# One decoder step on one core: 28 cache copies moved from SyncE's DMA queue to ScalarE's, and one VectorE product moved up

## The chip, the core and the metric

The kernel runs on one core of a Trainium2 chip. Five engines work side by side, each through its own list of instructions: TensorE (PE; PEld is its weight load), VectorE (DVE), ScalarE (ACT), GpSimd (POOL) and SyncE (SP), which here only issues DMAs. DMAs issued by SP, ACT and POOL go into three queues, and the same 16 DMA engines carry all of them. The metric is the device time of one execution in microseconds (us); lower is better.

## The reference, cut to what matters

One inference step of a small decoder: 256 prompt positions and 32 sample positions (8 sequences of 4), width 1024, two layers. Layer 0 mixes tokens with a recurrent branch and sliding-window attention, layer 1 with three groups of dilated attention; after each mixer stands a mixture of 64 experts with one shared expert. The step also returns the key/value caches moved on by 4 positions:

```python
for g in range(N_DIL):
    win, dil = DIL_WINDOWS[g], DIL_RATES[g]
    q, k, v = proj[:, :, g, 0], proj[:, :, g, 1], proj[:, :, g, 2]
    ...
        kv_buf = past[g]
        n_past = kv_buf.shape[1]
        k_all = jnp.concatenate([kv_buf[:, :, 0].astype(k.dtype), k], axis=1)
        v_all = jnp.concatenate([kv_buf[:, :, 1].astype(v.dtype), v], axis=1)
        o, lse = strided_window_decode(q[:, :, :, None], k_all, v_all, n_past, win, dil, slopes)
        new.append(jnp.stack([k_all[:, T:], v_all[:, T:]], axis=2))
...
def moe_ffn(x, w_router, router_bias, w_gate, w_up, w_down, ws_gate, ws_up, ws_down):
    ...
    shared = (jax.nn.silu(xf @ ws_gate) * (xf @ ws_up)) @ ws_down
    return (routed + shared.astype(F32)).astype(x.dtype).reshape(B, T, D)
```

All but the last 4 rows of each new sample cache are old rows, 4 places further up. There are 8 sequences and four caches: `swa` (128 rows), `dil1` (128), `dil2` (512) and `dil3` (1024).

## The kernel before

**Order of the work.** It is written by hand for each engine, in the order of time: layer 0's mixer, its post-norm (norm 0), the experts of layer 0, norm 1 ("layer 0's last norm"), layer 1's mixer, norm 2, the experts of layer 1, norm 3. Engines meet at semaphores only.

**Weights.** They stream through a ring of four SBUF slots. `load(layer, m, parts)` on SP waits until the reads of slot m % 4 are done and issues the DMAs of load m; PE's `wait_slot` waits until load m has landed. In layer 1, loads 0 to 5 are six column blocks of `w_in_odd` (3072 KB each, as 128 x 8 pieces of 3072 bytes), issued in the order 2, 3, 0, 1, 4, 5; loads 6 to 9 hold the old cache rows for the decode part (`dec`). Behind load 1, SP also issues the table `c_prompt` (576 KB), for which VectorE waits as `s_dp`.

**Layer 1's mixer on PE** (`od_stage_pe`) is a list of items, `OD_ITEMS`: first one value item (done within the norm, by `od_first_item`), then six query/key items on load 0, the value items on loads 1 and 2, six query/key items on load 3, six on load 4, six on load 5, with attention steps between. Item n goes into PSUM bank 2 + n % 2 and starts when item n - 2 has been copied out: ACT copies the even items, DVE the odd ones (`od_items_copy`), each in its own list.

**The copies.** The old cache rows go from HBM to HBM, one DMA for each sequence and cache, by `shift(kind, rows)`, with kind 0 to 3 for swa, dil1, dil2, dil3. All 32 are issued by SP, between its loads: four of dil3 in layer 0's mixer, four at the head of layer 0's experts, dil1, swa and four of dil2 in layer 1's mixer, four of dil2 at the head of layer 1's experts. Nothing waits for a copy except the end of the program, by `s_copy`.

**The shared expert.** Its hidden units come in two halves j. PE makes gate and up (`moe_shared_pe`), ACT the silu, DVE the product (`moe_shared_dve`), and PE multiplies by `ws_down` (`moe_shared_down_pe`), where it waits for the product of each half:

```python
for j in range(2):
    pe.wait_ge(s_sh, 2 * L + j + 1)
    tokens(0, (j,))
```

Then PE gathers the tokens of the first experts (`gather_pe`), for which DVE must have written the first selection matrix (`moe_first_slots_dve`).

**POOL** writes new cache rows and states to HBM, from its own queue. In layer 0 it stores four recurrent states (L2575); ACT's `first_part` waits for them (`s_sout`) before it writes over that memory.

Of the kernel before, what the change touches and what calls it, by code (L numbers as in the profile page):

```python
# [26 lines left out]
P = 128  # L27
# [5 lines left out]
NB, TS = 8, 4  # L33
# [25 lines left out]
WIN = (P, 512, 1024)  # L59
# [127 lines left out]
def build(nc, a, o):  # L187

    ctx = ExitStack()
    with ctx:  # L190
# [1186 lines left out]
        def moe_pos_dve(v, L):  # L1377
            M, ch = MO, route_chain[L]
            sm, sel, pos = M["cnt"], selb, M["pos"]
            counts, own, lead, ends = M["counts"], M["own"], M["lead"], M["ends"]  # L1380
            ch(v.memset(counts[:, 0:1], 0.0))
            v.wait_ge(s_ps, 2 * L + 1)
            ch(v.tensor_copy(counts[:, 1:1 + NE], ps[:, 3, 0:NE]))
            ch(v.tensor_tensor_scan(own, counts[:, 0:NE], starts, 0.0, ALU.add, ALU.max))
            ch(v.tensor_tensor(lead, own, starts, ALU.subtract))
            ch(v.tensor_tensor(ends, lead, counts[:, 1:1 + NE], ALU.add))
            ch(v.tensor_reduce(sm[:, 6:7], ends, AX.X, ALU.max))
            ch(v.tensor_scalar(sm[:, 7:8], sm[:, 6:7], float(CAP), None, ALU.is_le))
            ch(v.scalar_tensor_tensor(out=M["tab"], in0=slots_wide, scalar=sm[:, 7:8], in1=slots_narrow, op0=ALU.mult,
                                      op1=ALU.add))  # L1390
            ch(v.scalar_tensor_tensor(out=M["lead_sel"], in0=lead.unsqueeze(1).broadcast_to([P, 3, NE]), scalar=sm[:, 7:8],
                                      in1=sel, op0=ALU.mult, op1=ALU.mult))
            v.wait_ge(s_ps, 2 * L + 2)

            ch(v.scalar_tensor_tensor(out=pos, in0=ps[:, 2, 0:3 * NE].rearrange("p (t e) -> p t e", t=3), scalar=1.0,
                                      in1=sel, op0=ALU.add, op1=ALU.mult))
            ch(v.scalar_tensor_tensor(out=pos, in0=pos, scalar=-1.0, in1=M["lead_sel"], op0=ALU.add, op1=ALU.add))
            ch(v.tensor_copy(pos[NSA:2 * NSA, 2, :], pos[0:NSA, 2, :]))
            v.sem_inc(s_pos, 1)
# [46 lines left out]
        def moe_shared_dve(v, L, j):  # L1446
                v.wait_ge(s_sact, 2 * L + j + 1)
                v.wait_ge(s_sgu, 4 * L + 2 * j + 2)
                v.tensor_tensor(MO["sh"][:, j, :], MO["shg"][:, j, :], ps[:, 6 + j, 0:NT], ALU.mult).then_inc(s_sh, 1)
# [578 lines left out]
        def od_stage_act(act):  # L2028
            exps, copy, turned = odd_prompt_act(act)

            def start():
                exps(0)
                exps(1)

            def pause(n):
                if n % 2 == 0:
                    copy(n)
                    copy(n + 1)
                    if n:
                        turned(n // 2 - 1)  # L2040
                elif n < 15:
                    exps(n + 1)
                    exps(n + 2)
                else:
                    od_dec_exps(act, 0)

            od_items_copy(act, lambda dst, src: act.activation(dst, src, ACT.Copy), 0, start, pause)
            turned(7)
# [306 lines left out]
                      lambda h: ((h % 4) * 2 + h // 4) * HD)  # L2355
        N_OUT = {"l0": 0}

        @block.sync
        def _(sp):
            def load(layer, m, parts):  # L2360
# [3 lines left out]
                    sp.wait_ge(s_free[layer][slot_of(m)], n)  # L2364
                for dst, src in parts:
                    sp.dma_start(dst, src).then_inc(s_ring[layer][slot_of(m)], 16)

            def shift(kind, rows):

                name, w = (("swa", P), ("dil1", WIN[0]), ("dil2", WIN[1]), ("dil3", WIN[2]))[kind]  # L2370
                dst, src = o[f"{name}_kv_sample"], a[f"cache_{name}_kv"]
                for b in rows:
                    sp.dma_start(dst[0, b, 0:w - TS].rearrange("k a h d -> k (a h d)"),
                                 src[0, b, TS:w].rearrange("k a h d -> k (a h d)")).then_inc(s_copy, 16)

            def rows8(w):
                return w.rearrange("(p c) n -> p c n", c=NC)
# [94 lines left out]
                return parts  # L2472
            load(0, 3, out_even(0))
            load(0, 4, out_even(1))
            shift(3, range(4))
            load(0, 5, glu(slot_of(5), a["w_sh_gate"][0], a["w_sh_up"][0], a["w_sh_down"][0]))
            gain_bias(0, a["ln1_g"][0], a["ln1_b"][0])
            expert(0, 0, 0, True)
            shift(3, (4, 5))
            sp.wait_ge(s_otc, 2)  # L2480
            sp.wait_ge(s_mix[0], 8)
            router(0)
            expert(0, 0, 1, True)
            expert(0, 0, 2, True)
            gain_bias(1, a["ln2_g"][0], a["ln2_b"][0])
            shift(3, (6, 7))
            expert(0, 0, 3, True)
            more = more_experts(0)

# [10 lines left out]
            dec = a["dec"]  # L2500
            for m in range(6, 10):
                load(1, m, [(ring[:, slot_of(m), :], dec[0][:, (m - 6) * SLOT:(m - 5) * SLOT])])
                if m == 6:
                    shift(1, range(NB))
                elif m == 7:
                    shift(0, range(NB))
                    shift(2, (0, 1))
                elif m == 8:
                    shift(2, (2, 3))

            def w_out_odd(j):
                sp.dma_start(w_out[j], a["w_out_odd"][0, j * P:(j + 1) * P, :]).then_inc(s_w1, 16)
# [38 lines left out]
            expert(1, 0, 1, True)  # L2551
            expert(1, 0, 2, True)
            gain_bias(3, a["ln2_g"][1], a["ln2_b"][1])
            shift(2, range(4, NB))
            expert(1, 0, 3, True)
            more_experts(1)
            for t in range(3):
# [57 lines left out]
        @block.scalar  # L2615
        def _(act):
            st = EV["st_in"]
            for dst, src in ((st[0:24, :], a["state_lru_conv"][0].rearrange("b k n -> (b k) n")),
                             (st[24:32, :], a["state_lru_h"][0]), (st[32:36, :], a["conv_w"][0]),
                             (st[36:37, :], a["conv_b"]), (st[37:38, :], a["b_rgate"]), (st[38:39, :], a["b_igate"]),  # L2620
                             (st[39:40, :], a["lru_lambda"])):
                act.dma_start(dst, src).then_inc(s_ev_par, 16)
            copy = lambda dst, src: act.activation(dst, src, ACT.Copy)
            xt_copy(act, copy, 0, 0)
            ev_softplus_act(act)
            for k in range(6):
                ev_tile_act(act, k)
            ev_kvt_act(act)
            prompt_act(act, even, ev_dec_act(act))
            ev_lru_end_act(act)  # L2630
            ln_act(act, 0)
            for L in range(2):
                moe_act_head(act, L)
                moe_pairs_act(act, L)
                ln_act(act, 2 * L + 1)
                if L == 0:
                    od_stage_act(act)
                    od_dec_act(act)
                    ln_act(act, 2)

        @block.vector
        def _(v):
            v.memset(warm, 0.0).then_inc(s_pad, 1)
            v.memset(x_tok[:, 2, :], 0.0).then_inc(s_pad, 1)
            v.memset(stats[:, :, EPS_COL:EPS_COL + 1], EPS)
            xt_copy(v, v.tensor_copy, 0, 1)
            ev_prepare_dve(v)
            v.wait_ge(s_ident, 16)
            v.wait_ge(s_const, 32)
            for q in range(2):  # L2650
                v.tensor_copy(turn_b[:, q, 0:2, 6:P + 6], ident.unsqueeze(1).broadcast_to([P, 2, P])).then_inc(s_const, 1)
                v.tensor_copy(turn_b[:, q, 2, 6:NSA + 6], ident[:, 0:NSA]).then_inc(s_const, 1)
                v.tensor_copy(turn_b[:, q, 2, P + 6 - NSA:P + 6], ident[:, 0:NSA]).then_inc(s_const, 1)
            conv, scan_input, scan, gated = ev_lru_dve(v)
            ev_dec_qz(None, v)

            v.wait_ge(s_small, 64)
            ch = lru["chain"]
            ch(v.tensor_scalar(EV["sink"][:, NH:2 * NH], EV["sink"][:, 0:NH], -1.0, None, ALU.mult))
            ch(v.tensor_tensor(EV["sink"][:, 2 * NH:3 * NH], EV["sink"][:, 0:NH], row_head, ALU.mult))  # L2660
            ch(v.tensor_reduce(EV["sink"][:, 24:25], EV["sink"][:, 2 * NH:3 * NH], AX.X, ALU.add))
            prompt_dve(v, even, ev_dec_dve(v, conv, scan_input))
            ev_lru_end_dve(v, scan_input, scan, gated)
            logits_prepare(v)
            ln_dve(v, 0)
            for L in range(2):
                moe_rest_dve(v, L)
                moe_route_dve(v, L)
                moe_shared_dve(v, L, 0)
                moe_pos_dve(v, L)  # L2670
                moe_first_slots_dve(v, L)
                moe_shared_dve(v, L, 1)
                moe_passes_dve(v, L)
                moe_gates_dve(v, L)
                moe_rows_dve(v, L)
                moe_pairs_dve(v, L)
                ln_dve(v, 2 * L + 1)
                if L == 0:
                    od_stage_dve(v)
                    od_dec_dve(v)  # L2680
                    ln_dve(v, 2)
# [72 lines left out]
```

## Time and profile before

| | |
|---|---|
| median of 3 runs | 1503.39 us (1501.2 to 1504.23) |
| the profiled execution's own time | 1494.75 us |
| its span | 1492.9 us |
| PE busy | 1441.5 us, 97% of the span |
| DVE, ACT, POOL busy | 397.3, 385.1, 272.5 us |
| moved by DMA | 540.64 MB, mean 362 GB/s |
| SP's queue | 536.68 MB, 89.9% of what 16 engines can hold |
| ACT's queue | 0.08 MB |
| mean granted PE clock | 0.989 |

PE is at work almost all the time, so what makes PE wait lengthens the run. The DMA engines are nearly full on average; how full they are at a given place is told by the stretches below. Times in the rows are us from the span's start.

### The profile page before, as it was taken

How to read it: one execution, taken by the hardware profiler on the slowest of the kernel's cores; microseconds unless marked ns; L12 is line 12 of the kernel's file. 1: busy time of each engine (PE TensorE's matmuls, PEld its weight loads, DVE VectorE, ACT ScalarE, POOL GpSimd, SP SyncE). 2: the span in 40 equal slices, each digit the busy share in tenths (PEclk: the TensorE clock that was granted, in tenths of full speed). 3: DMA queues.
4: the chain of work that ended last, by engine and by line, in shares of the span. 5: the costliest groups of instructions: out<-in, count | busy, mean ns of one | idle time of the engine just before them, and what ended most of it. 6: DMA issues, size and time to landing. Idle time of an engine off the chain costs nothing.

```text
span 1492.9 us, 21046 instructions
## 1 busy us (share of the span) xinstructions
PE 1441.5 (97%) x7682; PEld 756.3 (51%) x7682; DVE 397.3 (27%) x1217; ACT 385.1 (26%) x806; POOL 272.5 (18%) x529
## 2 busy tenths in 40 slices
PE   9889899999999999999999999889999999999996
PEld 7554645355353553536667764644444453534532
DVE  3636711211112112123023223631212112121124
ACT  1243222222222222223012231312222222222223
POOL 0000124124042240100020120034041240412100
PEclk9999999999999999999999999999999999999998
DMA  9998999999999999987259596999999999999991
GB/s 323 328 317 297 378 405 418 421 394 429 396 397 428 392 430 394 394 366 292 85 225 327 210 384 280 396 355 424 428 423 416 393 430 396 400 422 392 428 395 75
DMA packets 62386, 540.64 MB, mean 362 GB/s; under 512 B 8005, under 2 KB 11973, under 8 KB 26756
## 3 DMA queue, kind: packets, MB, share of 16 engines
q1 hardware_dynamic: 60608, 536.68, 89.9%
q0 software_dynamic: 1664, 3.26, 0.7%
q8 instruction: 30, 0.49, 0.1%
q14 instruction: 16, 0.13, 0.0%
q10 hardware_dynamic: 68, 0.08, 0.0%
HBM read 535.56 MB, written 59.58 MB: 399 GB/s over the span
## 4 chain that ended last, share of the span: by engine, by line
PE 88%; DVE 6%; ACT 2%; DMA 2%; issue 1%; POOL 0%; SPq 0%; DVEq 0%
PE ps L1569 29%; PE ps L1591 15%; PE ps L1607 9%; PE ps L1535 8%; PE ps L1937 6%; PE ps L599 3%; PE ps L1896 3%; PE ps L1599 2%; PE ps L1552 2%; PE ps L2093 1%; PE ps L2259 1%; DMA arena<-in_w_out_odd 1%; PE ps L346 1%; PE ps L1577 1%; DMA out_lru_conv_sample<-arena 1%
## 5 line engine op out<-in xcount | busy, mean ns | idle before, releaser
L1569 PE MATMUL ps<-ring,xT 128*64 128x512 f32 x2048 | 450.4, 592 | 0.0
L1569 PEld LDWEIGHTS ps<-ring,xT 128*64 128x64 f32 x2048 | 147.5, 137 | 291.2 <-issue 291.2
L1591 PE MATMUL ps<-ring,arena 128*64 128x512 f32 x1024 | 233.8, 598 | 1.3 <-ACT arena L1685 1.3
L1607 PE MATMUL ps<-yy,pgt 128*128 128x512 f32 x496 | 141.9, 415 | 0.0
L1513 POOL TENSOR_TENSOR pm<-arena 128x1152 fp32r<-128x1152 bf16 x14 | 33.1, 2366 | 593.7 <-PE ps L1552 593.7
L1507 POOL TENSOR_SCALAR arena<-arena 128x64 bf16<-128x64 f32 x336 | 139.3, 444 | 2.8 <-POOLq L1503 2.8
L1763 DVE TENSOR_TENSOR yy<-arena,yy 128x512 fp32r<-128x512 f32 x124 | 80.2, 689 | 221.7 <-ACT yy L1697 221.7
L1692 ACT ACTIVATE arena<-ps 128x512 f32<-128x512 f32 x124 | 74.0, 597 | 226.7 <-PE ps L1591 226.7
L1591 PEld LDWEIGHTS ps<-ring,arena 128*64 128x64 f32 x1024 | 67.9, 136 | 113.4 <-issue 110.2
L1535 PE MATMUL ps<-pm,xp 128*128 128x384 f32 x640 | 119.1, 340 | 0.8 <-PE ps L1310 0.8
L1770 DVE SCALAR_TENSOR_TENSOR arena<-arena,ps 128x256 f32<-128x256 f32 x64 | 30.8, 481 | 325.5 <-ACT arena L1701 325.5
L1535 PEld LDWEIGHTS ps<-pm,xp 128*128 128x128 f32 x640 | 109.9, 188 | 5.8 <-issue 2.4
L1701 ACT ACTIVATE arena<-ps 128x256 f32<-128x256 f32 x64 | 24.7, 385 | 337.6 <-PE ps L1569 337.6
L1607 PEld LDWEIGHTS ps<-yy,pgt 128*128 128x128 f32 x496 | 84.9, 188 | 37.8 <-issue 25.5
L1937 PE MATMUL ps<-xT,ring 128*128 128x288 f32 x384 | 96.1, 407 | 0.9 <-PE ps L1945 0.5
L1681 ACT ACTIVATE xT<-ps 128x384 f32<-128x384 f32 x128 | 63.0, 492 | 120.3 <-PE ps L1535 120.3
L1744 DVE CAST pgt<-ps 128x256 fp32r<-128x256 f32 x64 | 27.2, 425 | 242.7 <-PE ps L1552 242.7
L1937 PEld LDWEIGHTS ps<-xT,ring 128*128 128x128 f32 x384 | 71.8, 190 | 21.1 <-issue 1.3
L1697 ACT ACTIVATE yy<-arena 128x512 fp32r<-128x512 f32 x124 | 70.6, 620 | 0.0
L599 PE MATMUL ps<-xT,ring 128*128 128x288 f32 x224 | 58.0, 410 | 0.0
L2606 POOL DMA_DIRECT2D out_dil_kv_prompt<-arena x12 | 8.2, 686 | 233.7 <-DVE arena L1999 200.7
L599 PEld LDWEIGHTS ps<-xT,ring 128*128 128x128 f32 x224 | 41.2, 190 | 10.0
(334 smaller groups left out, 1203.9 us busy)
## 6 DMA issues: line engine op xcount, KB each, us to landing
ring<-in_w_exp SPq DMA_DIRECT2D x128, 2048.0 KB, 12.2
ring<-in_w_exp SPq DMA_DIRECT2D x128, 1024.0 KB, 10.2
out_dil_kv_sample<-in_cache_dil_kv SPq DMA_DIRECT2D x8, 4080.0 KB, 34.7
ring<-in_dec SPq DMA_DIRECT2D x7, 3072.0 KB, 13.7
ring<-in_w_in_odd SPq DMA_DIRECT2D x6, 3072.0 KB, 14.4
out_dil_kv_sample<-in_cache_dil_kv SPq DMA_DIRECT2D x8, 2032.0 KB, 24.9
out_dil_kv_sample<-in_cache_dil_kv SPq DMA_DIRECT2D x8, 496.0 KB, 25.5
ring<-in_w_in_even SPq DMA_DIRECT2D x1, 3072.0 KB, 17.1
```

The lines of the kernel that those rows point to most:

```text
L599: ins = pe.matmul(ps[:, 4 + k % 2, 0:NT], w[:, c, k * P - 768 * m:(k + 1) * P - 768 * m], xT[:, c, 0:NT], start=c == 0, stop=c == NC - 1)
L1507: ins = pool.tensor_scalar(eo[:, k, t, window(e):window(e) + CAP], slots, cur[:, t, e:e + 1], None, ALU.is_equal)
L1535: ins = pe.matmul(ps[:, TOK_A + c % 2, 0:2 * REGION], xp[:, tile, c * P:(c + 1) * P], pm[:, tile // 2, :], start=tile == 0, stop=tile == 4)
L1569: ins = pe.matmul(ps[64 * u:64 * u + CAP, WORK, :], xT[:, c, first:first + CAP], w[:, c], start=c == 0, stop=c == NC - 1)
L1591: ins = pe.matmul(ps[64 * u:64 * u + CAP, TOK_A + hf, :], MO["hT"][:, j, 64 * u:64 * u + CAP], w[:, j, hf * BANK:(hf + 1) * BANK], start=j ...
L1607: pe.matmul(ps[:, 2 * t + hf, :], pgt[:, q % 2, t * P:(t + 1) * P], yy[:, part, hf * BANK:(hf + 1) * BANK], start=False, stop=False)
L1681: act.activation(xT[:, c, :], ps[:, TOK_A + c % 2, 0:2 * REGION], ACT.Copy).then_inc(s_xg[L], 1)
L1692: act.activation(MO["y"][:, hf * BANK:(hf + 1) * BANK], ps[:, TOK_A + hf, :], ACT.Copy).then_inc(s_yb[L], 1)
L1697: act.activation(yy[:, 0, half], MO["y"][:, half], ACT.Copy).then_inc(s_yb[L], 1)
L1763: v.tensor_tensor(yy[:, 1, half], MO["y"][:, half], full(yy[:, 0, half]), ALU.subtract).then_inc(s_yc[L], 1)
L1896: ins = pe.matmul(ps[:, item_bank(n), 0:384], xT[:, c, t * P:(t + 1) * P], w[:, c, 384 * (quarter % 2):384 * (quarter % 2) + 384], start=c ...
L1937: ins = pe.matmul(ps[:, bank, 0:NT], w[:, c, b_ * P:(b_ + 1) * P], xT[:, c, 0:NT], start=c == 0, stop=c == NC - 1)
```

## The change

The copies' helper becomes a function of the engine that issues. SP keeps the first four dil3 copies; the other 28 (four of dil3, then eight each of swa, dil1, dil2) are issued by ACT in one go, after the code of norm 1 and ahead of its work in layer 1's mixer. On DVE the product of the second half of the shared expert's units moves ahead of the first selection matrix, in both layers.

```diff
+        def shift(eng, kind, rows):
+
+            name, w = (("swa", P), ("dil1", WIN[0]), ("dil2", WIN[1]), ("dil3", WIN[2]))[kind]
+            dst, src = o[f"{name}_kv_sample"], a[f"cache_{name}_kv"]
+            for b in rows:
+                eng.dma_start(dst[0, b, 0:w - TS].rearrange("k a h d -> k (a h d)"),
+                             src[0, b, TS:w].rearrange("k a h d -> k (a h d)")).then_inc(s_copy, 16)
...
-            shift(3, range(4))
+            shift(sp, 3, range(4))
             load(0, 5, glu(slot_of(5), a["w_sh_gate"][0], a["w_sh_up"][0], a["w_sh_down"][0]))
             gain_bias(0, a["ln1_g"][0], a["ln1_b"][0])
             expert(0, 0, 0, True)
-            shift(3, (4, 5))
...
-            shift(3, (6, 7))
...
             for m in range(6, 10):
                 load(1, m, [(ring[:, slot_of(m), :], dec[0][:, (m - 6) * SLOT:(m - 5) * SLOT])])
-                if m == 6:
-                    shift(1, range(NB))
-                elif m == 7:
-                    shift(0, range(NB))
-                    shift(2, (0, 1))
-                elif m == 8:
-                    shift(2, (2, 3))
...
-            shift(2, range(4, NB))
...
                 ln_act(act, 2 * L + 1)
                 if L == 0:
+                    shift(act, 3, range(4, NB))
+                    for kind in range(3):
+                        shift(act, kind, range(NB))
                     od_stage_act(act)
...
                 moe_pos_dve(v, L)
+                moe_shared_dve(v, L, 1)
                 moe_first_slots_dve(v, L)
-                moe_shared_dve(v, L, 1)
                 moe_passes_dve(v, L)
```

On ACT, at the end of norm 1 (L443 writes the turned tokens that layer 1 reads) and the first items of layer 1's mixer (L2047, the copies of even items out of PSUM), the difference is this:

```order
 L443 ACTIVATE xT<-ps 128x4x128 x2
 L443 ACTIVATE xT<-ps 128x4x32 x2
+L2363 DMA out_dil3_kv_sample<-in_cache_dil3_kv 64x16320 x4
+L2363 DMA out_swa_kv_sample<-in_cache_swa_kv 16x1984 x8
+L2363 DMA out_dil1_kv_sample<-in_cache_dil1_kv 16x7936 x8
+L2363 DMA out_dil2_kv_sample<-in_cache_dil2_kv 32x16256 x8
 L2047 ACTIVATE arena<-ps 128x384
 L2047 ACTIVATE arena<-ps 128x288 x3
```

The 28 issues stand between the last turned tokens and ACT's first item; the shapes are rows x 4-byte elements.

On SP, from layer 1's weight loads 0 and 1 to the decode loads, there stood before:

```order
L2366 DMA ring<-in_w_in_odd 128x8x768 x2
L2495 DMA gb<-in_c_prompt 128x1152
L2366 DMA ring<-in_w_in_odd 128x8x768 x2
L2366 DMA ring<-in_dec 128x6144
L2373 DMA out_dil1_kv_sample<-in_cache_dil1_kv 16x7936 x8
L2366 DMA ring<-in_dec 128x6144
L2373 DMA out_swa_kv_sample<-in_cache_swa_kv 16x1984 x8
L2373 DMA out_dil2_kv_sample<-in_cache_dil2_kv 32x16256 x2
L2366 DMA ring<-in_dec 128x6144
L2373 DMA out_dil2_kv_sample<-in_cache_dil2_kv 32x16256 x2
```

At the same place stands now:

```order
L2374 DMA ring<-in_w_in_odd 128x8x768 x2
L2493 DMA gb<-in_c_prompt 128x1152
L2374 DMA ring<-in_w_in_odd 128x8x768 x2
L2374 DMA ring<-in_dec 128x6144 x4
L2506 DMA arena<-in_dec 128x1024
```

SP's loads keep their order and lose the copies between them.

On DVE, at the head of each layer's experts (L1397 and L1398 end the positions, L1407 and L1413 write the first selection matrix, L1449 is the shared product), the difference is, in both layers:

```order
 L1397 SCALAR_TENSOR_TENSOR arena<-arena 128x192
 L1398 COPY arena<-arena 32x64
+L1449 TENSOR_TENSOR mixT<-mixT,ps 128x288
 L1407 TENSOR_SCALAR pm_50<-arena 128x64 x12
 L1413 SCALAR_TENSOR_TENSOR pm_50<-arena,pm_50 128x64 x12
 L1417 CAST arena<-pm_50 128x1152
-L1449 TENSOR_TENSOR mixT<-mixT,ps 128x288
 L1424 TENSOR_SCALAR arena<-arena 128x64
```

The product moves ahead of 25 instructions that write the selection matrix and its narrow copy.

## Rows read from the trace of the kernel before

**Rows 1.** Stretches of layer 1's mixer: us, engines' busy time, PEclk, DMA share, GB/s
```profile
698.00:718.00 20.00, 19.80 (x82) 15.19 (x80) 1.37 (x3) 0.99 (x3) 0.00 (x0) 1.00 0.05 18
718.00:762.00 44.00, 42.97 (x185) 24.00 (x185) 2.78 (x5) 2.70 (x6) 3.87 (x6) 1.00 0.23 81
762.00:792.00 30.00, 29.37 (x152) 22.42 (x145) 10.73 (x23) 6.86 (x14) 3.75 (x6) 1.00 0.98 374
```

**Rows 2.** Order of time, PE: layer 1's query/key items on load 0, values, load 4
```profile
694.36 23.44 PE L1937 MATMUL ps<-xT,ring 128*128 128x288 f32 x96
...
718.13 4.11 PE L1896 MATMUL ps<-ring,xT 128*128 128x384 f32 x12 [0.33 <-PE ps L1937]
...
792.82 4.05 PE L1937 MATMUL ps<-xT,ring 128*128 128x288 f32 x16
```

**Rows 3.** Order of time, ACT's first item and SP's issues in the same stretch
```profile
694.55 0.49 ACT L2047 ACTIVATE arena<-ps 128x384 f32<-128x384 f32 x1 [0.56 <-PE ps L1896]
...
692.25 0.36 SPq L2495 DMA_DIRECT2D gb<-in_c_prompt  x1
...
717.92 0.55 SPq L2366 DMA_DIRECT2D ring<-in_w_in_odd  x1
```

**Rows 4.** Issues by line: duration in ns, min/median/max, first and last start
```profile
L2373 SPq DMA_DIRECT2D out_dil_kv_sample<-in_cache_dil_kv x24: 510/591/627, 39.1 to 949.4; - x24
...
L2622 ACTq DMA_DIRECT2D arena<-in_conv_b x1: 274/274/274, 2.1 to 2.1; - x1
```

**Rows 5.** DMA totals of 48:100, 834:848, 783:794 and 696:701, in this order
```profile
DMA packets 533, 17.45 MB, mean 336 GB/s; under 512 B 79, under 2 KB 79, under 8 KB 198
...
DMA packets 114, 4.21 MB, mean 301 GB/s; under 512 B 48, under 2 KB 48, under 8 KB 48
...
DMA packets 266, 4.10 MB, mean 372 GB/s; under 512 B 131, under 2 KB 131, under 8 KB 136
...
DMA packets 345, 1.18 MB, mean 235 GB/s; under 512 B 32, under 2 KB 32, under 8 KB 343
```

**Rows 6.** SP's queue q1 and POOL's q0, first in 770:774, then in 777:783
```profile
q1 hardware_dynamic: 268, 0.82, 54.6%
q0 software_dynamic: 251, 0.77, 47.9%
...
q1 hardware_dynamic: 105, 2.53, 98.0%
q0 software_dynamic: 64, 0.13, 5.6%
```

**Rows 7.** POOL's queue in 752:783 (packets, MB, share of 16 engines)
```profile
q0 software_dynamic: 724, 1.87, 16.1%
```

**Rows 8.** SP's early issues, in order of time
```profile
4.11 3.46 SPq L2445 DMA_DIRECT2D square<-in_c_square  x1
```

**Rows 9.** Head of layer 0's experts, in order of time: ACT's wait, then PE and DVE
```profile
144.07 1.06 ACT L425 ACTIVATE xp<-x_tok 128x1024 fp32r<-128x1024 f32 x1 [1.66 <-DMA out_lru_conv_sample<-arena]
...
168.84 4.04 PE L1286 MATMUL ps<-xT,ring 128*128 128x288 f32 x16
177.25 1.98 PE L1298 MATMUL ps<-ring,mixT 128*128 128x512 f32 x4 [2.08 <-DVE mixT L1449]
183.84 0.59 PE L1535 MATMUL ps<-pm,xp 128*128 128x384 f32 x2 [0.41 <-PE ps L1310]
...
171.09 2.04 DVE L1407 TENSOR_SCALAR pm<-arena 128x64 fp32r<-128x64 f32 x12
175.76 0.76 DVE L1417 CAST arena<-pm 128x1152 bf16<-128x1152 f32 x1
176.74 0.45 DVE L1449 TENSOR_TENSOR mixT<-mixT,ps 128x288 f32<-128x288 f32 x1 [0.22 <-DVE arena L1417]
```

**Rows 10.** Head of layer 1's experts: PE in order of time, then a stretch
```profile
974.08 3.07 PE L1298 MATMUL ps<-ring,mixT 128*128 128x512 f32 x4 [2.09 <-DVE mixT L1449]
...
974.80:978.20 3.40, 3.40 (x12) 0.65 (x11) 2.87 (x13) 0.00 (x0) 0.00 (x0) 0.51 1.00 344
```

More of the change, by code:

```diff
@@ L2366, in load @@
                     sp.dma_start(dst, src).then_inc(s_ring[layer][slot_of(m)], 16)
[L2368 to L2374, printed above, removed]
             def rows8(w):
```

## The prediction

> **What bounds the kernel now.** I read the stretches of layer 1's mixer first, because 28 copies move there, then PE in order of time, then the DMA queues. PE is the bound: from 694 to 792 it runs item after item, busy 42.97 of 44 us between 718 and 762 [rows 1]. The reader is to see the DMA share beside it: 0.05 from 698 to 718 and 0.23 from 718 to 762, so this is the emptiest place in the program; from 762 it is 0.98, with SP's own copies among the traffic [rows 1]. PE needs three loads in turn: load 0 from 694.36, load 1 for the values at 718.13, load 4 at 792.82 [rows 2]. In layer 1's mixer each weight load is waited for by the item that uses it, so a load that comes late lengthens the run.
>
> **The change, part by part.** *ACT's issues.* ACT is free at 693.99 (its first item starts at 694.55 after 0.56 us of idling) [rows 3]; the 28 issues stand there. The same DMA costs SP 591 ns, and a small load cost ACT 274 ns [rows 4]; so they hold ACT between 7.7 and 16.5 us. I take the upper end, since it is the same transfer. Behind them waits the copy of item 0, and for it PE's item 2: PE would reach that at 698.26 (694.36 plus a sixth of 23.44), and gets it at 694.0 + 16.5 + 0.6. So PE loses 12.8 us (4.0 at the low end). This counts only if nothing later makes PE wait longer.
>
> *The transfers.* 28 copies are 4 x 4080 + 8 x (124 + 496 + 2032) KB = 38.4 MB. The dil3 and dil2 copies, 33.4 MB, go in pieces of 65 KB (a row of 16320 or 16256 elements); where almost only such copies ran, 336 and 301 GB/s were moved, where dil1's pieces ran 372 [rows 5]. So they take 99 to 111 us, and swa and dil1 (5.1 MB) 14 us.
>
> *Who shares with them.* When ACT starts, load 1 and c_prompt are still on their way: 345 packets, 1.18 MB, move from 696 to 701 [rows 5], about 21 per DMA engine, of which c_prompt (128 rows) is 8 and load 1 thus 13. How two queues share an engine is seen where POOL's stores met SP's. From 770 to 774 SP sent 268 packets of 3.1 KB and POOL 251: one for one. From 777 to 783 SP's packets were 24 KB, and POOL's fell to 64 in 6 us, while SP sent 105 [rows 6]. By bytes POOL should have kept its 0.19 MB per us; it got 0.02. So the engines take turns by packet, whatever its size. A load in packets of 3072 bytes next to copies of 65 KB then gets one packet for each copy's piece.
>
> At 301 to 336 GB/s over 16 engines a piece of 65 KB takes 3.1 to 3.5 us. Load 1's last 13 packets then take some 43 us and land near 739 instead of 698, where PE wants them at 718.13 [rows 2]: 20 us lost, and the 12.8 us of ACT's issues are inside them. Load 4 is issued near 718 plus what PE has lost by then, behind c_prompt in SP's queue [rows 3]; it has 1024 packets, 64 per engine, and the copies have only 16 + 8 + 8 + 16 = 48 pieces per engine, so it cannot be through before the last copy. What must move until it lands: the copies (113 to 125 us), load 1's rest, c_prompt and load 4 (4.3 MB at 374 GB/s, 11.5 us [rows 1]) and POOL's stores of about 1.9 MB (16.1% of 31 us, 5 us [rows 7]). That is 129 to 141 us. A transfer starts about 1.5 us after its issue (an estimate: 696, where load 1 still fills the engines, is the first that can be shared), so from 695.5 load 4 lands at 824 to 837, and PE, which wanted it at 792.82, is 31 to 44 us late. I take **37 us**. PE's wait there is what remains, about 17 us, after the 20 us at load 1. Behind load 4 all copies are done: load 5, 3.1 MB, needs 8 us at 374 GB/s and is wanted six items later, over 23 us [rows 2], so nothing more is lost.
>
> *The clock.* After 2.09 us of waiting the granted clock stood at 0.51, the lower level (1.2 GHz), from 974.8 to 978.2 [rows 10]; 3.4 us at half speed lose **1.7 us**. I add it once, after the last long wait. The earlier waits' share lies inside the wait for load 4.
>
> *What leaves layer 0.* The copies issued there kept POOL's small stores from landing, and ACT waited 1.66 us for them [rows 9]. ACT's wait goes, but DVE's work on the next tile limits the gain: I take **0.7 us** (between 0 and 1.66). The expert loads that follow those copies hold up nobody in layer 0's loop, where PE is busy without a gap; the same holds for the four dil2 copies at layer 1's experts. They are worth nothing there.
>
> *The shared product.* In layer 0, PE waits 2.08 us for it, since DVE writes the selection matrix first (171.09 to 176.5, then the product at 176.74) [rows 9]. Moved up, it can run when PE's last gate and up product is done, at 172.88; PE is then still on the first half until 175.17, so the whole 2.08 us go. DVE idles from 171.1 to 172.9 and then does the product, so the selection matrix ends some 2.4 us later, near 178, while PE's gather (at 183.84 before, so near 181.8) is its first reader: hidden by PE's matmuls of the second half, and if that cover went it would cost those 2.4 us. In layer 1 the wait is 2.09 us, and the half-speed stretch behind it goes too, another 1.7 us [rows 10]. Sum **5.9 us**.
>
> **Sum.** 37 + 1.7 - 0.7 - 5.9 = +32.1 us. The profiled execution's own time of 1494.75 us becomes 1526.9; its span is 1.85 us shorter than that time. The median of the runs stands 8.64 us above the profiled time, so I forecast 1503.39 + 32.1 = **1535.5 us**, with 1529 to 1543 from the bounds of load 4's landing.
>
> **Rivals.** *B, the loads are not starved.* If an engine gave a small-packet queue many packets a turn, load 1's 13 packets would go in one or two turns and load 4 would land before 792. Only ACT's issues remain: 4.0 to 12.8, + 1.7 - 6.6, so -0.9 to +7.9 us: 1502.5 to 1511.3. The one-for-one counts speak against it; for it speaks that no row shows SP's and ACT's queues against each other under load. The Trainium skill, page "DMA: Bandwidth & Descriptors", section "Queues, rings and completion order", says that an engine drains a whole packet, typically of 9 to 17 descriptors, from one ring before it goes to the next. By that rule, if each piece is one descriptor, load 1's rest is one or two turns, and B would hold; the counts in rows 6 do not show such turns.
>
> *C, faster.* As B, but ACT's issues cost less than any row shows. The turning point is 0.26 us each: 28 x 0.26 = 7.2, less the 3.7 us that PE has in hand, + 1.7 or 0 for the clock, - 6.6, about -3 without the clock's fall. At 0.1 us each nothing is lost: 1496.8 us. ACT's 274 ns were single rows of 2 KB, the copies are larger; against it.
>
> *D, ACT's queue fills.* SP's seventh issue of the program was held for 3.46 us with large loads ahead of it [rows 8]. If ACT could have only some 17 copies under way, its last issue would wait for the dil3 copies, near 750; PE's item 2 would start 52 us late: +52 + 1.7 - 6.6 = +47, 1550 us. Against it: the copies make 48 pieces per engine, a single load of `w_in_odd` makes 64.
>
> **How the numbers follow.** Mine 0.66, B 0.20, C 0.07, D 0.07. Two tenths of a per cent, 3 us, is about what a measurement of this kernel tells from no change. B lies mostly above +3 us: 0.14 slower, 0.06 the same. With C that makes faster 0.07, the same 0.06, slower 0.87. The range 1508 to 1544 holds mine and B's upper half and leaves out C, D and B's lower half.
>
> **What would show it.** On PE: a wait near 718 of about 20 us and one ahead of L1937 near 813 of about 17 us, with load 1's and load 4's DMAs as releaser; the first copy of ACT's items 10 to 17 us late; DMA share near 1 from 696 to about 830; PE's wait at L1298 gone in both layers. Wrong if load 4's issue to landing stays under 30 us, if PE's first wait ends with ACT (B), or if ACT's issues last 50 us (D).

## The result, and the profile of the changed kernel

The change makes the kernel slower: 1524.51 us median of 4 runs (1524.22 to 1527.56) against 1502.43 us for before (1501.2 to 1504.23, 4 runs), a ratio of 1.016 (95% interval 1.0136 to 1.0184). The forecast was 1535.5 us with a range of 1508 to 1544. The profiled execution took 1524.76 us (span 1522.9) against 1494.75 (1492.9): profile against profile the change costs 30.0 us of span, where the prediction's sum said 32.1.

PE in order of time, at the places of [rows 2] (start, us, line and tiles; in brackets the idle time ahead and what ended it):

```profile
693.57 4.04 PE L1937 MATMUL ps<-xT,ring 128*128 128x288 f32 x16
713.02 22.40 PE L1937 MATMUL ps<-xT,ring 128*128 128x288 f32 x80 [15.41 <-ACT arena L2047]
735.72 5.40 PE L1896 MATMUL ps<-ring,xT 128*128 128x384 f32 x16 [0.30 <-PE ps L1937]
...
823.75 6.12 PE L1937 MATMUL ps<-xT,ring 128*128 128x288 f32 x16 [13.17 <-DMA ring<-in_w_in_odd]
```

The run of 96 matmuls that took 23.44 us without a break is torn after its first 16: PE waits 15.41 us for a copy by ACT. The values on load 1 (735.72) wait for no DMA, since PE comes to them late. Load 4's first item stands at 823.75 in place of 792.82, after 13.17 us for the load's DMA. ACT in order of time shows what held PE the first time, in place of [rows 3]:

```profile
692.93 2.57 ACTq L2363 DMA_DIRECT2D out_dil_kv_sample<-in_cache_dil_kv  x4
695.53 5.10 ACTq L2363 DMA_DIRECT2D out_swa_kv_sample<-in_cache_swa_kv  x8
700.66 11.77 ACTq L2363 DMA_DIRECT2D out_dil_kv_sample<-in_cache_dil_kv  x16
712.48 0.49 ACT L2047 ACTIVATE arena<-ps 128x384 f32<-128x384 f32 x1 [19.27 <-issue]
```

The 28 issues hold ACT from 692.93 to 712.48, 19.55 us or 0.70 us each, and the copy of item 0 comes right behind them. The stretches of [rows 1] read now (us, busy time of PE, PEld, DVE, ACT, POOL, then granted clock, DMA share, GB/s):

```profile
698.00:718.00 20.00, 4.98 (x11) 3.51 (x12) 0.11 (x1) 0.49 (x1) 0.00 (x0) 0.59 0.96 332
718.00:762.00 44.00, 43.05 (x153) 28.45 (x152) 2.59 (x5) 2.70 (x6) 0.00 (x0) 0.99 1.00 338
762.00:792.00 30.00, 29.27 (x162) 17.82 (x162) 6.51 (x15) 4.96 (x10) 7.60 (x12) 1.00 1.02 348
```

The place that was empty (DMA share 0.05 and 0.23) is full from end to end. Who gets the engines there is seen in the queues (packets, MB, share of 16 engines; q1 is SP's, q10 ACT's, q0 POOL's), first in 696:697, then in 697:698, 700:704 and 780:800:

```profile
q1 hardware_dynamic: 127, 0.41, 104.2%
...
q10 hardware_dynamic: 16, 1.04, 241.7%
q1 hardware_dynamic: 5, 0.02, 5.3%
...
q10 hardware_dynamic: 16, 1.04, 69.0%
q1 hardware_dynamic: 16, 0.07, 5.4%
...
q10 hardware_dynamic: 142, 6.18, 89.4%
q1 hardware_dynamic: 141, 0.43, 6.7%
q0 software_dynamic: 142, 0.25, 3.3%
```

Up to 697 SP's loads have the engines alone. From then on one packet of SP moves for each piece of a copy: 16 of 4.4 KB on average beside 16 of 65 KB in 4 us, and from 780 to 800 all three queues move the same number, 141 or 142, while the bytes are 6.18, 0.43 and 0.25 MB. The DMA issues (KB each, us from issue to landing) say what that does to SP's loads: `c_prompt` took 8.9 us before, and load 1, issued at 678.33 before and at 677.54 now, took 20.9. In order `c_prompt` and load 1 now, then load 1 before:

```profile
gb<-in_c_prompt SPq DMA_DIRECT2D x1, 576.0 KB, 52.4
...
ring<-in_w_in_odd SPq DMA_DIRECT2D x1, 3072.0 KB, 41.7
...
ring<-in_w_in_odd SPq DMA_DIRECT2D x1, 3072.0 KB, 20.9
```

So load 1 lands at 719.2 in place of 699.2, 20 us later, and ahead of PE's late arrival at 735.72.

Load 4 is issued at 735.54, and of the loads in 690:900 it is the one with the longest way, 88.1 us (10.7 before), so it lands at 823.6:

```profile
DMA to landing us min/median/max: 9.8/41.1/88.1
```

The granted clock around both waits (columns as above):

```profile
701.50:713.00 11.50, 0.00 (x0) 0.00 (x0) 0.00 (x0) 0.49 (x1) 0.00 (x0) 0.50 1.13 383
713.00:718.60 5.60, 5.58 (x12) 3.97 (x13) 0.00 (x0) 0.00 (x0) 0.00 (x0) 0.50 0.82 269
...
814.00:823.70 9.70, 0.00 (x0) 0.00 (x0) 0.00 (x0) 0.00 (x0) 0.00 (x0) 0.51 0.92 337
823.70:827.80 4.10, 4.05 (x9) 2.94 (x10) 0.00 (x0) 0.00 (x0) 0.00 (x0) 0.50 1.03 416
```

The clock stood at its lower level (1.2 GHz) in the idle time and for some us of work behind it. The price is read from the items: 80 matmuls took 22.40 us where 80 of the 96 of [rows 2] take 19.53 (+2.9), and 16 took 6.12 where [rows 2] have 4.05 (+2.1).

Last, the shared product: DVE and PE at the head of layer 0's experts, and PE at the head of layer 1's, in place of [rows 9, 10]:

```profile
173.98 0.45 DVE L1449 TENSOR_TENSOR mixT<-mixT,ps 128x288 f32<-128x288 f32 x1 [2.05 <-PE ps L1286]
...
176.09 1.98 PE L1298 MATMUL ps<-ring,mixT 128*128 128x512 f32 x4
...
1005.41 1.98 PE L1298 MATMUL ps<-ring,mixT 128*128 128x512 f32 x4
```

PE waits for the product in neither layer, and layer 1's four matmuls take 1.98 us in place of 3.07. The next group behind them was slow too; before, then now:

```profile
977.07 1.08 PE L1304 MATMUL ps<-ring,mixT 128*32 128x256 f32 x8
...
1007.32 0.64 PE L1304 MATMUL ps<-ring,mixT 128*32 128x256 f32 x8
```

**The account.** From item 0 to load 4's first item before needs 98.46 us (694.36 to 792.82) and the change 130.18 (693.57 to 823.75): +31.7. The half-speed item adds 2.1, item 0 itself stands 0.8 earlier, and layer 1's shared product gives back 2.09 of wait and 1.6 of slow matmuls (1.09 on the first four, 0.5 behind them): 31.7 + 2.1 - 0.8 - 3.7 = +29.3, where the spans differ by 30.0. The remaining 0.7 us are not traced to a place.

### The profile page after: what moved, and what is told of

It reads as the page before. It is cut to its first block, busy times and chain, and to the rows that moved or that the text cites. A ratio compares the mean times of both kernels' runs of the same rounds, so it can differ in the third digit from the quotient of the medians.

```text
span 1522.9 us, 21046 instructions
## 1 busy us (share of the span) xinstructions
PE 1446.2 (95%) x7682; PEld 759.2 (50%) x7682; DVE 397.2 (26%) x1217; ACT 384.5 (25%) x806; POOL 271.7 (18%) x529
## 4 chain that ended last, share of the span: by engine, by line
PE 86%; DVE 7%; ACT 2%; issue 1%; DMA 1%; ACTq 1%; another core or an unknown queue 1%; POOL 0%; SPq 0%; DVEq 0%; POOLq 0%
PE ps L1569 29%; PE ps L1591 15%; PE ps L1607 8%; PE ps L1535 7%; PE ps L1937 6%; PE ps L599 3%; PE ps L1896 3%; PE ps L1599 2%; PE ps L1552 2%; DMA arena<-in_w_out_odd 1%; ACTq L2363 1%; PE ps L2259 1%; PE ps L346 1%; PE ps L1577 1%; PE ps L2093 1%
## 5 line engine op out<-in xcount | busy, mean ns | idle before, releaser
L1763 DVE TENSOR_TENSOR yy<-arena,yy 128x512 fp32r<-128x512 f32 x124 | 80.3, 689 | 221.6 <-ACT yy L1697 221.6
L1937 PE MATMUL ps<-xT,ring 128*128 128x288 f32 x384 | 101.2, 422 | 29.5 <-ACT arena L2047 15.6
L1535 PE MATMUL ps<-pm,xp 128*128 128x384 f32 x640 | 119.2, 340 | 0.9 <-PE ps L1310 0.9
L1535 PEld LDWEIGHTS ps<-pm,xp 128*128 128x128 f32 x640 | 110.2, 188 | 5.7 <-issue 2.5
L1937 PEld LDWEIGHTS ps<-xT,ring 128*128 128x128 f32 x384 | 74.7, 198 | 52.0 <-ACT arena L2047 16.3
L599 PE MATMUL ps<-xT,ring 128*128 128x288 f32 x224 | 61.2, 427 | 0.0
L599 PEld LDWEIGHTS ps<-xT,ring 128*128 128x128 f32 x224 | 43.1, 198 | 11.0
```

What stands on the lines that cost most here:

```text
L599: ins = pe.matmul(ps[:, 4 + k % 2, 0:NT], w[:, c, k * P - 768 * m:(k + 1) * P - 768 * m], xT[:, c, 0:NT], start=c == 0, stop=c == NC - 1)
L1535: ins = pe.matmul(ps[:, TOK_A + c % 2, 0:2 * REGION], xp[:, tile, c * P:(c + 1) * P], pm[:, tile // 2, :], start=tile == 0, stop=tile == 4)
L1763: v.tensor_tensor(yy[:, 1, half], MO["y"][:, half], full(yy[:, 0, half]), ALU.subtract).then_inc(s_yc[L], 1)
L1937: ins = pe.matmul(ps[:, bank, 0:NT], w[:, c, b_ * P:(b_ + 1) * P], xT[:, c, 0:NT], start=c == 0, stop=c == NC - 1)
```

## The experiments

Theory T is the prediction's: the loss is made by ACT's issues ahead of item 0 and by the copies' pieces taking turns with a load's small packets, and the copies otherwise cost nothing. Runs one to four and five to eight were taken together, the last by itself, each beside runs of before on the same chip.

**Before again** (`e1_before_again`), with no edit: how far the profile and the median of before lie apart by chance.

> The kernel before, unchanged, timed against itself and profiled anew. The profiled execution of before lay 8.6 us under its timed runs, that of the change 0.3 us under its own. Theory M (the one profile of before was a quick execution): the new profile and the timed runs agree at 1501 to 1504 us, and PE's clock stretches or one wait make up some 8 us against the first profile. Rival N (profiling itself quickens before): the new profile is near 1495 us again, its timed runs near 1502. The ratio is 1.000 by both.

Measured: 1498.21 us median (1494.8 to 1504.28, 12 runs), 1497.61 for before (1494.72 to 1503.68, 23 runs), ratio 1.0007 (0.999 to 1.0024); the span of its profile is 1493.5. One kernel spreads over 9 us, and its profiled execution (1495.35) stood near the low end again, 2.9 us under its median. Neither theory came out whole: M expected the profile at the median, N a median near 1502. In later runs the profile lies above its median (1494.25 against 1492.45 for the shared product alone, 1494.25 against 1491.08 with both cures). So an offset of 8.64 us between a profile and a median of three runs is spread, not a constant that a changed kernel inherits.

**The shared product alone** (`e2_shared_alone`), in before:

```diff
                 moe_pos_dve(v, L)
+                moe_shared_dve(v, L, 1)
                 moe_first_slots_dve(v, L)
-                moe_shared_dve(v, L, 1)
```

> Before, with only the product of the second half of the shared units moved ahead of the first selection matrix. My step: PE's waits of 2.08 and 2.09 us at the second half go, and layer 1's half-speed stretch with 1.7 us: -5.9 us, ratio 0.996. Rival: the later selection matrix holds PE's gather, and nothing is won (ratio 1.000), with a wait of some 2 us at L1535 in place of that at L1298.

Measured: 1492.45 us (1490.05 to 1499.03, 12 runs), ratio 0.9964 (0.9948 to 0.9981): 5.2 us between the medians, for 5.9 forecast. PE waits for the product in neither layer, in order of time in layer 0 and layer 1:

```profile
178.47 1.98 PE L1298 MATMUL ps<-ring,mixT 128*128 128x512 f32 x4
...
973.80 1.98 PE L1298 MATMUL ps<-ring,mixT 128*128 128x512 f32 x4
```

The rival fell: PE's gather at L1535 does not wait for the later matrix. This part of the change is a gain, and the copies' part costs some 5 us more than the whole change shows.

**The issues spread** (`e3_spread`): the change, with the 28 issues behind ACT's first three copied items.

```diff
+            def behind(n):
+                for _ in range({0: 8, 2: 10, 4: 10}.get(n, 0)):
+                    kind, b = copies.pop(0)
+                    shift(act, kind, (b,))
...
-                    shift(act, 3, range(4, NB))
-                    for kind in range(3):
-                        shift(act, kind, range(NB))
```

> The change, with ACT's 28 issues put behind its first three items of layer 1's mixer (8, 10 and 10), so that no item's copy stands behind them. Theory T (engines take turns by packet, load 4 lands when the copies end): PE's wait of 15.4 us at item 2 goes, but PE then reaches load 4 some 18 us earlier and waits there about 30 us instead of 13.2; the time stays within 6 us of the changed kernel's (1518 to 1525 us). Rival S (the waits add up): 15.4 us and the 3 us of half speed behind them are won, 1506 us.

Measured: 1525.74 us (1521.69 to 1531.49, 4 runs), ratio 1.0191 (1.016 to 1.0222), within the 6 us of the change that T had allowed and just above its 1518 to 1525. PE in order of time:

```profile
693.17 23.44 PE L1937 MATMUL ps<-xT,ring 128*128 128x288 f32 x96
...
820.58 5.78 PE L1937 MATMUL ps<-xT,ring 128*128 128x288 f32 x16 [28.80 <-DMA ring<-in_w_in_odd]
```

ACT's hold is gone, the 96 matmuls run through in 23.44 us again, and nothing is won, so rival S fell: the wait of 15.4 us turns up at load 4, which takes 103.7 us from its issue at 716.74. What sets the time is when load 4 lands (820.4 here, 823.6 in the change); the hold only decides where PE waits for it.

**Weights in blocks** (`e4_blocks`): the change, with the weights of layer 1's mixer stored as six blocks, so that a load is 128 packets of 24 KB and not 1024 of 3 KB. ACT's issues stay together.

```diff
+            def odd_block(m):
+                return [(ring[:, slot_of(m), :], a["w_in_odd"][0, m].rearrange("(p c) n -> p (c n)", c=NC))]
...
-                load(1, m, in_cols(a["w_in_odd"][0], m, 6 * 768))
+                load(1, m, odd_block(m))
```

> The change, with the weights of layer 1's input projection stored in HBM as six blocks, so that loads 0 to 5 move the same bytes in 128 packets of 24 KB instead of 1024 of 3 KB. Copies and issues as in the change. Theory T (turns by packet): load 4 needs 8 turns per DMA engine instead of 64, lands within 25 us of its issue, PE's wait of 13.2 us and the 2 us of half speed behind it go: 1509 us; ACT's hold of 15 us stays. Rival U (the engines are simply full, and share by bytes): load 4 lands as late as in the change, 1524 us.

Measured: 1511.45 us (1507.58 to 1514.36, 4 runs), ratio 1.009 (1.0061 to 1.0118). Load 4, issued at 733.24, lands after 20.2 us with the copies still on their way, and PE, in order of time, waits for ACT alone:

```profile
710.50 22.62 PE L1937 MATMUL ps<-xT,ring 128*128 128x288 f32 x80 [14.83 <-ACT arena L2047]
...
808.12 4.05 PE L1937 MATMUL ps<-xT,ring 128*128 128x288 f32 x16
```

In 740:744, its queues (packets, MB, share of 16 engines):

```profile
q10 hardware_dynamic: 17, 1.04, 64.5%
q1 hardware_dynamic: 17, 0.42, 26.4%
```

One for one again, but SP's packet now carries 24 KB. The same bytes beside the same copies land in 20 us instead of 88: packets, not bytes, are what the engines share out, and rival U fell.

**Both cures** (`e5_spread_blocks`): the edits of the two runs above together.

> The change with both cures at once: ScalarE's issues 8, 10 and 10 behind its first three copied items, and the weights of layer 1's mixer stored as six blocks, so that a load is 128 packets of 24 KB. Theory T (the loss is two waits, ACT's hold at item 2 and load 4's late landing, and nothing else): both go, with the half-speed stretches behind them. From the blocks' run, 13.8 us above before, 14.8 us of hold and about 3 us of clock go: some 4 us faster than before, a ratio of 0.997 (0.994 to 1.000), with no wait of PE over 1 us between 694 and 800. Rival V (the copies beside the first items also slow PE's own work or delay the later loads): PE's items or a load between 720 and 860 still wait, and the ratio stays above 1.003.

Measured: 1491.08 us (1488.73 to 1497.74, 10 runs), before 1500.26 (1492.59 to 1506.38, 25 runs), ratio 0.9947 (0.9928 to 0.9967). All 28 copies are in ACT's queue; load 4 lands after 35.1 us, early enough, and PE has no wait above 0.5 us from 690 to 860. From 762 to 800 the stretch (columns as above) has PE busy throughout beside DMA engines that are full:

```profile
762.00:800.00 38.00, 37.37 (x212) 28.37 (x205) 11.60 (x25) 8.96 (x18) 3.74 (x6) 1.00 1.01 394
```

Rival V fell, and the time lies within T's range, near its lower end: the ratio is that of the shared product alone, within the intervals.

**Fewer copies** (`e6_fewer_copies`): issues spread, weights as they were, but the eight dil2 copies back in SP's queue at their old places, so that ACT issues 21.8 MB in place of 38.4.

```diff
+            copies = [(3, b) for b in range(4, NB)] + [(kind, b) for kind in range(2) for b in range(NB)]
+                for _ in range({0: 6, 2: 7, 4: 7}.get(n, 0)):
...
+                if m == 7:
+                    shift(sp, 2, (0, 1))
+                elif m == 8:
+                    shift(sp, 2, (2, 3))
...
+            shift(sp, 2, range(4, NB))
```

> The change with ScalarE issuing 20 of the copies only (dil3, swa and dil1, 21.8 MB), 6, 7 and 7 behind its first three copied items; the 8 copies of dil2 stay in SyncE's queue at the places where they were before. The weights keep their small packets. Theory T (a load of small packets lands when the copies end, so only the copies' amount decides): 21.8 MB at 320 GB/s take 68 us, so the copies end near 765; load 4 has its 3.1 MB through some 10 us later, before PE wants it near 792: no wait, and what is left is the shared product, -5 to -6 us: a ratio of 0.9965 (0.994 to 0.999). Rival W (a load is late because two queues share at all, whatever the copies' amount): load 4 lands after 792 still, with some 20 us of wait in place of 28.8, a ratio of about 1.013.

Measured: 1491.57 us (1489.98 to 1496.54, 8 runs), ratio 0.9951 (0.9929 to 0.9973). Load 4 needs 58.7 us from 716.76 and lands at 775.4, as T had worked out (some 10 us after 765), 16 us before PE asks for it without a wait:

```profile
791.62 4.05 PE L1937 MATMUL ps<-xT,ring 128*128 128x288 f32 x16
```

A load that takes 48 us longer than before (58.7 against 10.7) costs nothing as long as it lands before its item; rival W fell.

**The change again** (`e7_change_again`), beside the last two and the next.

> The change itself once more, beside the others on one chip. The first comparison gave 1.016 (1.0136 to 1.0184); the waits add up to +33.0 us at the end of layer 1's mixer and the shared product gives some 3 back in layer 1, so 1.018 to 1.021 if before's runs lie near 1497 us as they did on the second chip; 1.016 if near 1502.

Measured: 1525.28 us (1521.46 to 1527.51, 4 runs), ratio 1.0167 (1.0138 to 1.0196), with the two waits at 15.31 and 11.91 us. It repeats the first comparison; the upper forecast, 1.018 or more, was for a before near 1497 us.

**Shared product and blocks** (`e8_shared_and_blocks`): before with the edits of the second and the fourth run; all copies stay with SP.

> The kernel before with the shared product moved up and the weights of layer 1's mixer stored as six blocks; all copies stay in SyncE's queue. Theory T: before, no item of the mixer waits for a load, so the blocks are worth nothing and the run repeats the shared product alone: a ratio of 0.9965 (0.995 to 0.998). Rival X (the loads of before are near the edge too, and larger packets also free the transfers behind them): 0.990 to 0.994. Rival Y (packets of 24 KB push back POOL's small stores, and what waits for those comes late): above 0.998.

Measured: 1494.96 us (1490.71 to 1500.79, 12 runs), ratio 0.9961 (0.9943 to 0.998). The blocks are worth nothing measurable where the copies stay in the loads' own queue, as T said: load 4 takes 10.2 us, for 10.7 before. Rivals X and Y fell.

**Smaller pieces** (`e9_small_pieces`): the change with the dil3 and dil2 copies cut into pieces of 8.2 KB.

```diff
+                    n = 2040 if kind == 3 else 2032
+                    cut = lambda x: x.rearrange("k a h d -> (k a h d)").rearrange("(q r n) -> r q n", q=8, n=n)
+                    eng.dma_start(cut(dst[0, b, 0:w - TS]), cut(src[0, b, TS:w])).then_inc(s_copy, 16)
```

> The change with the dil3 and dil2 copies cut into pieces of 8.2 KB (2040 and 2032 elements, 256 per DMA engine in place of 32), issued where the change issues them; the loads keep their packets of 3 KB. If the engines take turns by packet whatever its size (theory T), a load's packet now stands behind 8.2 KB and not behind 65 KB: 64 turns of 0.40 + 0.15 us make some 35 us, so load 4 lands near 772, before PE wants it near 808. ScalarE's hold of 15 us at item 2 stays with its 3 us of half clock: the same as the run with six blocks, a ratio of 1.009 (1.006 to 1.012). If the engines shared by bytes or by queue instead, or a load simply had to wait for the copies issued before it, load 4 would land after the copies as in the change (87 to 88 us after its issue), PE would wait 12 to 13 us there, and the ratio would be 1.017 again. If small pieces are dearer to move, the copies last longer, and c_prompt's landing (52 us in the change) does not come down.

Measured: 1579.52 us (1576.55 to 1582.24, 4 runs), before 1503.07 (1495.57 to 1504.38, 7 runs), ratio 1.0538 (1.0492 to 1.0584). The expected time was missed by far, and by a cause that no theory had named for this run. ACT's issues in order of time: the fourth dil3 copy, then the swa and the dil1 copies:

```profile
693.17 11.93 ACTq L2366 DMA_DIRECT2D out_dil_kv_sample<-in_cache_dil_kv  x1
...
705.12 19.49 ACTq L2368 DMA_DIRECT2D out_swa_kv_sample<-in_cache_swa_kv  x8
724.64 7.01 ACTq L2368 DMA_DIRECT2D out_dil_kv_sample<-in_cache_dil_kv  x8
```

Three dil3 copies, 96 pieces for each DMA engine, were issued in 2.12 us (691.05 to 693.17); the fourth held ACT for 11.93 us, and so on to 780.0. When the fourth was issued, none of ACT's pieces had moved yet; in 691:693.2 SP's queue is alone:

```profile
q1 hardware_dynamic: 287, 0.88, 102.8%
```

When it was through, at 705, ACT's queue had moved 404 pieces, 25 per engine. PE waited 84.87 us for item 0's copy:

```profile
780.60 21.23 PE L1937 MATMUL ps<-xT,ring 128*128 128x288 f32 x80 [84.87 <-ACT arena L2047]
```

That is the prediction's rival D: a queue with too many pieces outstanding holds its engine. In the change it didn't happen, with 48 pieces per engine in all. Load 4, issued only at 801.95, still met the tail of the copies and landed after 21.2 us without a wait; in 806:814 its queues read:

```profile
q10 hardware_dynamic: 270, 2.06, 71.2%
q1 hardware_dynamic: 272, 0.84, 29.0%
```

One for one at 8 KB, too, though the delayed issue means that this run doesn't test load 4's landing in the middle of the copies. `c_prompt` and load 1 do test it, since they meet the first pieces. Load 1 takes 24.3 us in place of 41.7, and `c_prompt` 14.6 in place of 52.4:

```profile
gb<-in_c_prompt SPq DMA_DIRECT2D x1, 576.0 KB, 14.6
```

So the same loads in the same packets come through sooner when the pieces beside them are smaller, which is T's claim, and the expectation's last case (`c_prompt` doesn't come down) fell.

## Why the prediction came out as it did

The direction, the place and the main step (load 4 starved by the copies' pieces) were those of the forecast; the size was 2.1 us too high in the sum and 11 us too high in the median. That the sum came so near is in part luck: load 4's landing was taken 5.3 us too high, and layer 0 gave 0.8 us where 2.8 (0.7 and 2.08) had been taken.

One of the prediction's own signs of being wrong did come: PE's first wait ended with ACT. It was meant to tell B, but the other sign of the same step, load 4's way, said the opposite (88.1 us, where under 30 would have been wrong). So the first of the two forecast waits had the wrong cause; the second, forecast near 813 with about 17 us, came at 810.6 with 13.17 and with load 4's DMA at its end.

*Turns by packet* was the step on which everything hung, and it held: read from SP and POOL [rows 6], it was true of three queues at once (142, 141, 142 packets), with copies' pieces of 65 KB and of 8 KB against loads' packets of 3 to 24 KB. The run with blocks (load 4 in 20.2 us, not 88.1), the run with fewer copies (landing at the forecast 775) and the run with small pieces (`c_prompt` in 14.6 us, not 52.4) show it as cause, not only as a count. Rival B fell with it. The evidence in [rows 6] was weaker than the prediction made it: in the second stretch the counts are 105 to 64, not one for one, and POOL's packets were smaller there (2.0 KB for 3.1), so its bytes fell for that reason too. The Trainium skill, page "DMA: Bandwidth & Descriptors", section "Queues, rings and completion order", has an engine drain a packet of typically 9 to 17 descriptors before it turns to the next ring; if each counted piece is a descriptor, the trace differs: one from each queue per turn, at each of these sizes. The prediction's step from such turns to B was also too short, since it gave many packets a turn to the loads' queue alone; with as many pieces a turn for the copies, a load would stand behind all of them.

*Load 4's landing* was the largest term, and mis-sized: 37 us were taken, with bounds of 31 and 44, and it measured 31.7 counted from item 0, as in the account. The copies were priced at 301 to 336 GB/s and POOL's stores and the loads added behind them, 129 to 141 us in all; from the first copy's piece at 697 to 823.6 there are 126.6 us, in which the trace moves 43.89 MB at 347 GB/s, 38.44 of them the copies, 3.96 SP's and 1.41 POOL's.

*PE's wait of 20 us for load 1* failed. Load 1 was starved, but by half of what had been worked out: it landed at 719.2 and not near 739. The copies' first pieces moved in 697:698, four us after ACT's first issue at 692.93, where 1.5 us had been estimated (no run shows the 1.5), and from there to 719.2 there is room for 6 or 7 turns of 3.1 to 3.5 us (an estimate), where 13 packets had been counted. What PE waited for first was ACT's hold, and when PE reached the values at 735.72 load 1 had landed 16 us earlier. `c_prompt`, 52.4 us on its way, landed at 743.8, ahead of its first reader on DVE at 785.6. The time didn't change by the failed step, since the wait at load 4 is only what is left of one lateness, and ACT's hold stood where load 1's wait was expected.

*ACT's issues* cost 0.70 us each, more than SP's 0.591, which had been taken as the upper end, so rival C fell: PE lost 15.41 us, not 12.8. The spread run shows that this is no term of the sum as long as load 4 is late, and the run with blocks shows what it costs alone: 14.8 us and 3.1 us of lower clock (22.62 us for 80 matmuls).

*The clock* cost 2.1 us behind the last wait for 1.7 taken. *Layer 0's stores*: ACT no longer waits for them (its L425 starts without idling at 144.34), but the 0.7 us can't be read off in the end, because item 0 starts anywhere from 691.6 to 696.0 us in the eleven profiles, from 691.6 to 695.7 in the seven that carry the whole change up to there. In the change's profile two stretches of layer 0's mixer (76.9 to 80.3 and 100.8 to 104.2) stand at 0.50 of the clock where before has 1.00, which may be where its gain went. *The shared product* was right in mechanism, and in size within what a run tells (5.2 between the medians for 5.9; in the profiles 2.08 in layer 0 and 3.7 in layer 1).

*The offset of 8.64 us* was the worst number: it treated the distance of one profile from the median of three runs as fixed. The change's profile (1524.76) lies on its median (1524.51). With no offset the forecast would have been 1526.9. Single executions of before differ by up to 14 us, and the mean granted clock that the record has for each goes with the time: of the 25 beside the fifth to eighth run, the shortest (1492.59 us) had 0.992 and the longest (1506.38) 0.982. A hundredth of 1500 us is 15 us, an estimate that covers the whole spread. Why the clock differs stays open. The difference between +30 us (profiles) and +22 and +25 us (medians) goes with it: the profile of before (1494.75, clock 0.989) is one of its short executions.

**What the copies' move can bring.** With both waits cured (ratio 0.9947), with most copies moved (0.9951), and with none moved (0.9964 and 0.9961), the intervals overlap. No gain from moving the copies is measured; one smaller than these intervals (each some 3 us either way) is not ruled out. The Trainium skill, page "DMA: Bandwidth & Descriptors", section "Issuing engines are not separate DMA queues", says the same in general (the transfers run on the same 16 engines, and another issuer saves only the time of issuing), and these ratios agree. All four beat both kernels, and the simplest edit among them is the shared product alone.

## What to carry to other kernels

Before a large background transfer is moved to an idle queue, count packets and not bytes: a load that shares engines with copies gets one packet per piece of theirs, so a load of more packets per engine than the copies have pieces lands only when they end (here 64 against 48, and 88.1 us in place of 10.7). Store such loads in few large packets, or put beside them no more copies than end before the load is wanted. An issue is work of its engine: on an engine that stands in the critical chain put DMAs between its work, not ahead of it, and keep the pieces in flight below what the queue takes (here 48 per DMA engine passed without a hold, and 128 did not).

## What the runs showed of the hardware that was not expected

- ACT's queue took 96 pieces per DMA engine at once and not 128: the fourth copy of 32 pieces per engine held ACT for 11.93 us, where the same copy in four pieces per engine was issued in 0.64 (2.57 us for four). No run shows where between 96 and 128 the limit lies.
- An HBM-to-HBM issue held ACT for 0.52 to 1.25 us (median 0.61); the first of its data moved some 4 us after the first issue (697 for 692.93).
- Three queues, one of them POOL's, share an engine packet by packet (142, 141, 142 in 20 us).
